# A latent attention layer: where its two norms are applied, who loads the residual rows, and when GpSimd's sums begin

## The diff under test

- The query latents are no longer normed. `qt_hi` and `qt_lo` come from PSUM times the gain; the root mean square is taken per query token in a column, divided into the attention scale, and used as the exponential's scale and the maximum's factor.
- The sums of squares of the key latents are gathered in 8 partitions (one per token block) by 16 matmuls with `pick`; root and reciprocal run on 8x128, and 8 matmuls with `spread` bring the result to all partitions.
- The rotary queries and the last two query pairs run with the rank chunk outermost, and the slot of the first query weight tile is free after its chunk. Rounds of `w_qb` come earlier on ScalarE; half of the `h32` products move from VectorE to ScalarE.
- SyncE loads the first norm's rows and `xa`; the factor alpha moves into VectorE's residual addition. The tile `w_gu 0 0 1` is split by VectorE, and `w_o 3` has a split slot of its own.
- GpSimd's sums begin behind `qr_rest` and no longer behind `kr_done`.

```diff
     out = [("w_qb", (k,), HEADS * (NOPE + ROT), (1, 2, 0)[k]) for k in range(QC)]
     out += [("w_kvb", (g,), TW, 1 + g) for g in range(2)]
-    out += [("w_o", (k,), TW, (0, 1, 2, 0)[k]) for k in range(4)]
+    out += [("w_o", (k,), TW, (0, 1, 2, 4)[k]) for k in range(4)]
...
-    out += [(name, idx, TW, (1, 2, 0, 3)[(m if m < 3 else m - 3) % 4]) for m, (name, idx) in enumerate(order)]
-    out += [("w_qkv", (k,), TW, k % RING) for k in range(6)]
-    out += [("w_o1", (i, k), TW, (2 * i + k) % RING) for i in range(2) for k in range(2)]
+    out += [(name, idx, TW, (m if m < 3 else m - 3) % 4) for m, (name, idx) in enumerate(order)]
+    out += [("w_qkv", (k,), TW, (k + 2) % RING) for k in range(6)]
+    out += [("w_o1", (i, k), TW, (2 * i + k + 2) % RING) for i in range(2) for k in range(2)]
     for b in range(NF + 1):
         if b < NF:
-            out += [("w_gu", (1, b, 0), TW, 1), ("w_gu", (1, b, 1), TW, 2)]
+            out += [("w_gu", (1, b, 0), TW, 0), ("w_gu", (1, b, 1), TW, 1)]
         if b:
-            out += [("w_dn", (1, b - 1), TW, 0 if b < NF else 1)]
+            out += [("w_dn", (1, b - 1), TW, 2 if b < NF else 0)]
     return out
...
-POOL_SPLIT = [WT["w_qb", 1], WT["w_qb", 2], WT["w_kvb", 0], WT["w_gu", 0, 0, 1]]
+POOL_SPLIT = [WT["w_qb", 1], WT["w_qb", 2], WT["w_kvb", 0]]
...
-        q_rms = at("q_rms", [P, NT], F32, 155)
-        q_rinv = at("q_rinv", [P, NT], F32, 156)
-        q32 = at("q32", [P, QC, NT], F32, 157)
-        kv_rms = at("kv_rms", [P, SEQ], F32, 164)
+        kv_rms = at("kv_rms", [NB, P], F32, 155)
+        kv_inv = at("kv_inv", [NB, P], F32, 156)
+        pick = at("pick", [P, NB, NB], F32, 127)
+        spread = at("spread", [NB, NB, P], F32, 120)
...
-        w_hi = [hi_ring[:, k, :] for k in range(RING)] + [at("w_hi3", [P, TW], F32R, 152)[:]]
-        w_lo = [lo_ring[:, k, :] for k in range(RING)] + [at("w_lo3", [P, TW], F32R, 164)[:]]
+        w_hi = [hi_ring[:, k, :] for k in range(RING)] + [at("w_hi3", [P, TW], F32R, 152)[:], at("w_hi4", [P, TW], F32R, 172)[:]]
+        w_lo = [lo_ring[:, k, :] for k in range(RING)] + [at("w_lo3", [P, TW], F32R, 164)[:], at("w_lo4", [P, TW], F32R, 164)[:]]
...
             for n in range(len(W)):
                 load_w(n)
+                if n == WT["w_gu", 0, 0, 0]:
+                    sp.wait_ge(s_mm[1], HEADS)
+                    for row, dst in enumerate((ln_g[0], ln_b[0])):
+                        sp.dma_start(dst[:], A["ln"][0, row].partition_broadcast(P)).then_inc(rows_in[0], 16)
+                    sp.dma_start(xa[1][:], A["xo"][1]).then_inc(xo_in, 16)
+                    sp.wait_ge(dense_mm, len(DENSE))
+                    sp.dma_start(xa[0][:], A["xo"][0]).then_inc(xo_in, 16)
...
                     for f in range(QC):
                         mm = q_latent(c, f)
                     mm.then_inc(lat_mm, 1)
-                    for f in (KVC, 0, 1):
+                    for f in range(KVC):
                         kv_latent(c, f).then_inc(lat_mm, 1)
+                    pe.wait_ge(qt_split, 1)
+                    for t in range(2):
+                        for f in range(QC):
+                            mm = pe.matmul(ps[:, 7, NT + t:NT + t + 1], q_sq[:, f, tok(t)], ones[:, 0:1], start=t + f == 0,
+                                           stop=f == QC - 1, skip_group_check=True)
+                    mm.then_inc(ssq_mm, 1)
+                    kv_latent(c, KVC).then_inc(lat_mm, 1)
                     break
...
                     kv_latent(c, f)
-                if c % 2:
-                    h_fold((c + 1) // 2)
+                    if c % 2 and f == 1:
+                        h_fold((c + 1) // 2)
...
-            pe.wait_ge(sq_ok, 1)
-            for c in range(QC):
-                mm = pe.matmul(ps[:, 7, NT:2 * NT], ones[:], q_sq[:, c, :], start=c == 0, stop=c == QC - 1, skip_group_check=True)
+
+            pe.wait_ge(consts, 6)
+            for c in range(KVC):
+                pe.wait_ge(sq_ok, 1 + c)
+                for r in range(NB):
+                    mm = pe.matmul(ps[0:NB, 7, 0:P], pick[:, r, :], kv_sq[:, c, tok(r)], start=c == 0 and r == 0,
+                                   stop=c == KVC - 1 and r == NB - 1, skip_group_check=True)
             mm.then_inc(ssq_mm, 1)
-            pe.wait_ge(kr_prod, 1)
-            for c in range(KVC):
-                pe.wait_ge(sq_ok, 2 + c)
-                for i in range(2):
-                    mm = pe.matmul(ps[:, 4 + i, :], ones[:], kv_sq[:, c, half(i)], start=c == 0, stop=c == KVC - 1,
-                                   skip_group_check=True)
-            mm.then_inc(ssq_mm, 1)
-
-
-            def queries(p):
+
+            def query(p, e, c):
+                h = 2 * p + e
+                return three(ps[:, QPAIR_BANK[p], e * NT:e * NT + NT], wt(WT["w_qb", c], h * NOPE, (h + 1) * NOPE),
+                             (qt_hi[:, c], qt_lo[:, c]), c == 0 and e == 0, c == QC - 1)
+
+            for p in QPAIRS[:2]:
+                if p == QPAIRS[1]:
+                    pe.wait_ge(rms_ok, 2)
                 for e in range(2):
-                    h = 2 * p + e
                     for c in range(QC):
-                        n = WT["w_qb", c]
                         if p == QPAIRS[0] and e == 0:
-                            need_w(n)
-                        mm = three(ps[:, QPAIR_BANK[p], e * NT:e * NT + NT], wt(n, h * NOPE, (h + 1) * NOPE),
-                                   (qt_hi[:, c], qt_lo[:, c]), c == 0 and e == 0, c == QC - 1)
+                            need_w(WT["w_qb", c])
+                        mm = query(p, e, c)
                 mm.then_inc(q_mm, 1)
-
-            pe.wait_ge(qt_split, 1)
-            queries(QPAIRS[0])
-            pe.wait_ge(rms_ok, 2)
+                if p == QPAIRS[0]:
+                    pe.wait_ge(kr_prod, 1)
+                    pe.wait_ge(lat_norm, 1)
+                    for r in range(NB):
+                        mm = pe.matmul(ps[:, 4 + r // 4, tok(r % 4)], spread[:, r, :], kv_inv[:], start=True, stop=True,
+                                       skip_group_check=True)
+                    mm.then_inc(ssq_mm, 1)
+            pe.wait_ge(rms_ok, 3)
             for i in range(2):
-                pe.wait_ge(consts, 6)
                 mm = pe.matmul(ps[:, 4 + i, :], turn[:], kr_terms[:, half(i)], start=True, stop=True, skip_group_check=True)
             mm.then_inc(kr_mm, 1)
-            queries(QPAIRS[1])
             pe.wait_ge(lat_norm, KVC + 1)
-            for t in range(2):
-                for c in range(QC):
+            for c in range(QC):
+                for t in range(2):
                     mm = three(ps[:, t, :], (qt_hi[:, c, tok(t)], qt_lo[:, c, tok(t)]),
                                wt(WT["w_qb", c], HEADS * NOPE, HEADS * (NOPE + ROT)), c == 0, c == QC - 1)
-                mm.then_inc(qr_mm, 1)
-            for p in QPAIRS[2:]:
-                queries(p)
+                    if c == QC - 1:
+                        mm.then_inc(qr_mm, 1)
+                for p in QPAIRS[2:]:
+                    for e in range(2):
+                        mm = query(p, e, c)
+                    if c == QC - 1:
+                        mm.then_inc(q_mm, 1)
+                if c < QC - 1:
+                    mm.then_inc(qr_mm, 1)
...
             def slot_done(n):
                 name, idx, _, _ = W[n]
                 if name == "w_qb":
-                    return q_mm, HEADS // 2
+                    return (q_mm, HEADS // 2) if idx[0] == QC - 1 else (qr_mm, idx[0] + 1)
...
+                elif SLOT[n] == RING + 1:
+                    act.wait_ge(t_mm, 4 * HEADS)
                 elif SLOT[n] == RING:
-                    act.wait_ge(xa_ok[0], 2)
+                    act.wait_ge(xa_ok[0], 1)
...
-                act.activation(h_hi[:, c % 3, :].rearrange("p (g n) -> p g n", g=4), x, ACT.Identity,
-                               scale=hmod[:, c, 1:2], bias=hmod[:, c, 0:1]).then_inc(hhi_ok, 1)
+                ins = act.activation(h_hi[:, c % 3, :].rearrange("p (g n) -> p g n", g=4), x, ACT.Identity,
+                                     scale=hmod[:, c, 1:2], bias=hmod[:, c, 0:1])
+                if c % 2:
+                    if c >= 2:
+                        act.wait_ge(h_split, c - 1)
+                    ins = act.activation(h32[:, 1, :].rearrange("p (g n) -> p g n", g=4), x, ACT.Identity,
+                                         scale=hmod[:, c, 1:2], bias=hmod[:, c, 0:1])
+                ins.then_inc(hhi_ok, 1)
...
+            round_wi(0)
...
             for c in range(0, KC, 2):
-                round_wi(c)
-                round_wi(c + 1)
+                if c:
+                    round_wi(c)
+                    round_wi(c + 1)
                 scale_h(c)
+                if c == 0:
+                    round_wi(1)
+                if c == KC - 2:
+                    split(WT["w_qb", 0])
                 scale_h(c + 1)
                 if c == 0:
```

(149 more changed lines are left out.)

## The program it belongs to

```python
mod = silu(c) @ ada_w[i] + ada_b[i]            # six vectors: shift, scale, gate, twice
h = x * (1 + sc_m) + sh_m
lat = h @ w_in                                 # q_lat 384 | kv_lat 256 | k_rope 64
q = (rms_norm(q_lat, q_norm) @ w_q_b)          # 8 heads x (128 plain + 64 rotary)
kv = (rms_norm(kv_lat, kv_norm) @ w_kv_b)      # 8 heads x (128 keys + 128 values)
k_rope = rope(k_rope)                          # shared by the heads
s = (q_nope @ k_nope.T + q_rope @ k_rope.T) * (128 + 64) ** -0.5
o = softmax(causal(s)) @ v
x = layer_norm(alpha * x + g_m * (o @ w_o), g, b)
h = x * (1 + sc_f) + sh_f
y = (silu(h @ w_gate) * (h @ w_up)) @ w_down
x = layer_norm(alpha * x + g_f * y, g, b)
rms_norm(x, g) = x * rsqrt(mean(x * x) + 1e-6) * g
```

## Baseline

| what | value |
|---|---|
| time, median of 3 runs (range) | 740.26 us (739.68 to 741.03) |
| the profiled execution: its own time / span of its slowest core | 744.62 us / 742.8 us |
| busy: PE, DVE, ACT, POOL | 637.8, 534.5, 320.6, 270.0 us |
| PE busy and granted clock, 80 to 100 us | 15.95 us of 20, 0.76 |
| PE busy and granted clock, 100 to 120 us | 13.27 us of 20, 0.71 |
| PE busy and granted clock, 140 to 220 us | 80.00 us of 80, 0.81 |
| PE busy and granted clock, 280 to 300 us | 7.89 us of 20, 0.77 |
| mean of a 128x2048 weight split: DVE L1268, ACT L942 | 2.44 us, 1.90 us |

### Profiler output for the unedited kernel

The page is one execution under the profiler, slowest core; times in us unless marked ns, Lnnn a source line. Parts: engine busy times, 40 slices in busy tenths (PEclk is TensorE's granted clock), DMA queues, the critical chain, the costliest instruction groups (busy, mean ns, idle before and its releaser), DMA issues.

```text
span 742.8 us, 8038 instructions; the slowest of 8 cores (731.2 to 742.8 us)
## 1 busy us (share of the span) xinstructions
PE 637.8 (86%) x3002; PEld 520.7 (70%) x3002; DVE 534.5 (72%) x630; ACT 320.6 (43%) x427; POOL 270.0 (36%) x250
## 2 busy tenths in 40 slices
PE   0788887999999895297899999999959988799994
PEld 0677576799998773175677877878738646688883
DVE  4879585375657451986898888986795457889986
ACT  2533433645454321141433333334434465577772
POOL 8000307879989894695111121110320220600000
PEclk9999876888888998598999999999989899999998
DMA  7996312343525265175899999996235009999970
GB/s 212 310 293 207 121 49 86 114 142 114 170 85 170 86 207 171 39 264 200 290 334 319 319 332 312 307 342 232 72 116 225 1 24 290 311 326 346 341 286 28
DMA packets 40280, 152.15 MB, mean 205 GB/s; under 512 B 4241, under 2 KB 16561, under 8 KB 29746
## 3 DMA queue, kind: packets, MB, share of 16 engines
q1 hardware_dynamic: 26770, 104.38, 42.6%
q0 software_dynamic: 13472, 47.26, 18.7%
HBM read 151.10 MB, written 0.52 MB: 204 GB/s over the span
## 4 chain that ended last, share of the span: by engine, by line
PE 53%; POOL 20%; DVE 12%; DMA 6%; ACT 4%; issue 4%; SPq 0%; DVEq 0%; ACTq 0%; POOLq 0%
PE ps L428 15%; PE ps L430 15%; PE ps L429 15%; POOL acc L1771 11%; POOL ada_raw L1768 5%; DVE w_lo L1268 4%; POOL ada_raw L1757 2%; DMA acc<-in_ada_b 2%; ACT w_hi L942 2%; PE ps L441 1%; DMA xa<-in_xo 1%; DVE ht L1525 1%; PE ps L658 1%; DMA w_raw<-in_w_gu 1%; DVE ada_acc L1548 1%
## 5 line engine op out<-in xcount | busy, mean ns | idle before, releaser
L1268 DVE TENSOR_TENSOR w_lo<-w_raw,w_hi 128x2048 fp32r<-128x2048 f32 (+1 forms) x81 | 197.6, 2444 | 45.4 <-ACT w_hi L942 44.4
L942 ACT ACTIVATE w_hi<-w_raw 128x2048 fp32r<-128x2048 f32 (+1 forms) x85 | 159.7, 1895 | 52.8 <-PE ps L430 48.0
L428 PE MATMUL ps<-w_hi,ht_hi 128*128 128x512 f32 x296 | 124.5, 421 | 17.6 <-DVE w_lo L1268 14.9
L430 PE MATMUL ps<-w_hi,ht_lo 128*128 128x512 f32 x296 | 118.3, 400 | 0.0
L429 PE MATMUL ps<-w_lo,ht_hi 128*128 128x512 f32 x296 | 118.3, 400 | 0.0
L1771 POOL TENSOR_TENSOR acc<-acc,ada_raw 128x1024 f32<-128x1024 f32 x32 | 80.1, 2504 | 12.1 <-DMA acc<-in_ada_b 9.7
L428 PEld LDWEIGHTS ps<-w_hi,ht_hi 128*128 128x128 f32 x296 | 57.5, 194 | 34.4 <-DVE w_lo L1268 17.0
L1823 POOL DMA_DIRECT2D ada_raw<-in_ada_w x48 | 25.3, 529 | 132.5 <-DVE acc L1548 88.6
L429 PEld LDWEIGHTS ps<-w_lo,ht_hi 128*128 128x128 f32 x296 | 57.5, 194 | 12.1 <-issue 1.2
L430 PEld LDWEIGHTS ps<-w_hi,ht_lo 128*128 128x128 f32 x296 | 57.1, 193 | 12.6
L428 PE MATMUL ps<-w_hi,ft_hi 128*128 128x512 f32 x132 | 52.7, 399 | 5.7 <-DVE w_lo L1268 4.6
(11 more groups left out here) (283 smaller groups left out, 1433.9 us busy)
## 6 DMA issues: line engine op xcount, KB each, us to landing
w_raw<-in_w_gu SPq DMA_DIRECT2D x44, 1024.0 KB, 8.8
ada_raw<-in_ada_w POOLq DMA_DIRECT2D x80, 512.0 KB, 6.9
w_raw<-in_w_dn SPq DMA_DIRECT2D x22, 1024.0 KB, 9.9
ada<-in_ada_w SPq DMA_DIRECT2D x8, 1024.0 KB, 14.5
w_raw<-in_w_o SPq DMA_DIRECT2D x8, 1024.0 KB, 6.2
w_raw<-in_w_qkv SPq DMA_DIRECT2D x6, 1024.0 KB, 5.2
w_raw<-in_w_qb SPq DMA_DIRECT2D x3, 768.0 KB, 13.1
x_c<-in_xt SPq DMA_DIRECT2D x4, 512.0 KB, 11.6
```

What stands on the lines that cost most here:

```text
L428: pe.matmul(out, stat[0], mov[0], start=first, stop=False, skip_group_check=True)
L430: return pe.matmul(out, stat[1], mov[0], start=False, stop=last, skip_group_check=True)
L942: act.activation(w_hi[SLOT[n]][:, 0:width], land[LAND[n]][:, 0:width], ACT.Copy).then_inc(w_rounded, 1)
L1268: dve.tensor_tensor(w_lo[SLOT[n]][:, 0:width], land[LAND[n]][:, 0:width], w_hi[SLOT[n]][:, 0:width].bitcast(F32), ALU.subtract).then_inc(w ...
```

## On the chip

Run time went down by 3.5%.

The changed kernel took 715.75 us (median; 710.43 to 716.60) against 740.64 us: ratio 0.965, 95% interval 0.9601 to 0.9698, so 25 us faster. All times and ratios measured here leave out the executions in which the cores of one die ran slower as a whole, as happened with the kernel before too (776.03 us in one). The median of the eight cores' spans fell further than the slowest core, from 734.5 to 704.9 us. The profiled execution took 716.60 us, its slowest core (core 7) 714.8 us.

A forecast was written before the change was run, and what follows sets the result against it. Up to the end of attention TensorE was taken to bound the kernel wherever it is fed. The sum was 740.3 - 7 (latent norms) - 20 (first layer norm) = 713, plus 2 for the clock: 715 us, range 706 to 726.

The forecast's parts named there:

- the front: Latent norms and the weight split before the values: forecast to give 7 us of the 740.3 us.
- the term for the clock: Whole kernel: a lower granted clock, with fewer pauses, was forecast to add 2 us to the sum of 713.
- The step on the first norm: First layer norm, rows loaded early, runs beside the second block's projections: about 22 us go, 2 given back, so 20.
- the 3 us of the forecast: Gap before the feed-forward part: transposes, rounding and a subtraction were to remain, some 3 us.
- the 2 us forecast for the split: VectorE splitting the second weight tile (2.4 us) ahead of the second norm was to give back 2 us.
- of the 11 us in sight I count 7: Latent norms and hidden weight split: 7 of 11 us counted, as VectorE has rotations, splits and residues before the values.
- about 5 us: Latent norm: gain from dropping the query norm and narrowing the 6.47 us reciprocal, at the cost of 16 and 8 matmuls.
- VectorE's rotations then lead to the values: Before the first value outputs: VectorE has rotations, splits and residues queued ahead, so 7 of 11 us count.
- the feed-forward part just shifts: Feed-forward part: with both TensorE and DMA near full, it only moves in time; no term in the sum.
- The opposite way named in the forecast: Transfer-paced feed-forward layer absorbs the gains, small matmuls and longer VectorE queue cost 4 us: 744 us; chance of slower 0.02.

## Review

### Why the prediction was right, and which steps were off

The forecast was 715 us and the measured time 715.75 us, against 740.64 us. The mechanism held in both places. That the number fits to within 1 us is partly luck: the front gave 4 us more than forecast and the norm 3 us less, the eight heads took 2.5 us that the forecast did not have, the term for the clock had the wrong sign, and the median core gained 29.6 us where the slowest gained 25.

The main cause, 17 us of it: the residual rows for the first norm were asked for by GpSimd behind its chain of sums, and everything behind the attention layer waited for them. With SyncE loading them, the norm of token block 0 runs beside the projections of block 1, and TensorE's gap between its last projection and the feed-forward part fell from 25.5 to 5.6 us in the median of the cores (to 3.0 on the slowest). That single part, in the kernel before, gave 12.8 us (ratio 0.9827), and the stage from the last exponential to the first gated product went from 68.8 to 54.5 us; in the whole change it went to 51.9.

The step on the first norm, that all but 3 us of TensorE's gap go ("about 22 us") and VectorE's split of the second weight tile gives back 2, so 20, was too high by 3: the stage gave 16.9 us. It took VectorE's norm products at 0.75 us each, but beside GpSimd they took longer on every core. On seven cores this was in block 0's norm, beside the last of GpSimd's sums (2.44 us on core 1), and the gap left was 5.2 to 8.8 us; on the slowest core block 0's norm had none, and the gap was the 3 us of the forecast. That reading is argued from the traces; no run took GpSimd away from block 0's norm. In block 1's norm the products took up to 2.52 and 2.71 us beside GpSimd's residual rows, on the slowest core, where TensorE waited 5.67 us. With GpSimd beginning these rows only behind both norms the products were 0.75 us on all eight cores, and the time from the first feed-forward matmul to the first gated product fell from 13.1 to 11.7 us, which shows that cause; against the 9.8 us of the kernel before that leaves 1.9 us, the 2 us forecast for the split. The kernel got no faster by it (720.16 us), as GpSimd's next condition loads then came late and TensorE waited 2.1 to 10.2 us for a gated product. The page "SBUF — State Buffer" of the Trainium skill, section "SBUF: two separate sides", says that a VectorE operation with two SBUF inputs and a GpSimd operation that reads SBUF exclude each other for a whole instruction. The trace agrees: 2.4 to 2.7 us beside GpSimd, 0.75 us without it.

The step "of the 11 us in sight I count 7" for the latent norms was too low: the first exponential comes 11.4 us earlier. The term that was mis-sized is the key norm's reciprocal. With it put back on 128 by 1024 elements (6.55 us) the first exponential was 7 us later and the kernel took 720.02 us, so it alone is worth as much as was forecast for the entire front. The forecast had lumped it with the query norm in "about 5 us". That VectorE's rotations then lead to the values was right: the new wait stands before v_lo, 2.4 us, and giving the weight slot free late, which puts 6.9 us of waiting before the values, cost 3 us at the first exponential. What leaving out the query norm gave by itself was not run.

The step "for a lower granted clock, with fewer pauses, I add 2" had the wrong sign. A core was at 1.2 GHz for 81.9 us of the span before and for 52.9 us after (medians): fewer pauses went with a fuller clock.

That the eight heads got 2.5 us longer (111.3 to 113.8) was not forecast. It goes with the later start of GpSimd's sums: with the earlier condition put back they took 110.8 us. The three kernels that have that condition took 110.8 to 111.9 us there, the five with the later one 113.0 to 114.1. Why is open. So the later start carries none of the gain; with the earlier condition the kernel took 710.38 us (ratio 0.9587, 0.9563 to 0.9611, against 0.965, 0.9601 to 0.9698), a little faster if anything.

The step "the feed-forward part just shifts" held for the whole change, 228.3 to 226.4 us, but not as a rule. With the residual rows left to GpSimd and all else changed, this part took 219.3 us, 9 us less than before; with GpSimd's later residual rows 230.4 us. The opposite way named in the forecast, that this part absorbs the gains and the kernel takes 744 us, did not occur, but a part of it did: of those 9 us only 2 were left in the whole change. So the loads of the rows and the rest of the change don't add: alone they give 12.8 and 17.5 us, together 25. What shortens the feed-forward part there is open.

### What to carry to other kernels

When an engine with a long fixed chain also issues loads or rescales that others wait for, look in the chain of waits for the load right behind it, and give it to a queue that is idle, as soon as its buffer is free. A reciprocal is worth narrowing before the broadcast rather than after it when it stands alone on the path. When a gap closes, ask which two engines now run beside each other that didn't before: here the norm's term missed by that, and moving the contender away from one of the two norms gained nothing, since loads were queued behind it.

### What the runs showed of the hardware

- A VectorE reciprocal took 6.55 us on 128x1024, 0.94 us on 8x128 and, in the kernel before, 1.75 us on 128x256: 6.4, 7.3 and 6.8 ns a column, so in these three it went by the columns, and having 8 partitions in place of 128 did not help.
- The 16 fp32 matmuls that gather the sums in eight rows took 3.66 us on a core at full clock (core 1 of the changed kernel), and the 8 that spread the result, of 128 columns each, 2.05 us. On the slowest core, whose granted clock was 0.5 and then 0.81 there, they have 5.45 and 2.34 us in the chain of waits.
- TensorE's granted clock shows three levels: 1.0 (2.4 GHz), 0.5 (1.2 GHz) in stretches behind pauses, and 0.81 for 130 to 160 us in all, on cores 0 and 1 in the profiled execution before, on cores 6 and 7 in that after and on cores 2 to 5 in that of the kernel with GpSimd's later residual rows; the other cores of the same executions had none of it. Where it fell in the heads it cost some 6 us: 119.3 and 120.1 us on cores 6 and 7 of the changed kernel, 112.6 to 114.8 on the others. The slowest core of the profile before and of that after both had it, so it does not explain why the slowest core gained less than the median core; that stays open.
- On single cores of other kernels too TensorE waited for a gated product, 8.3 us on core 0 of the kernel whose weight slot is given free late: that core needed 712.1 us, while five of the others ended under 706. In every such case GpSimd had finished its residual rows 24 us or more after VectorE's norm of block 1, and its next condition loads came behind them; where it took 18.5 us or less there was no such wait.
